# Retention of a two-layer decoder trunk: from a loop per head to one loop over 64 head and tile pairs

## The diff under test

Every head and tile pair gets a number n from 0 to 63 (head n // 16, tile n % 16), and one loop of 66 turns runs over all of them. In turn n stand the mixer of n - 1, V, scores and gate of n, and the transposes and output of n - 2. A rotary job is now eight matmuls, one half of q or k of one group G (16 groups over the four heads, four jobs each); one job stands in each turn, six jobs earlier than its number, so that the first six stand in the first FFN's last down projections. q and k of a group go to a ring of three buffers; DVE works on 512 columns at a time with one set of four buffers. V, gate, both halves of the output and the rotary jobs take banks 0, 1 and 5 in rotation. V and gate are matmuls of 512 columns, with weights stored as half tiles. The k transposes and scores share bank 7. The variance is turned into the inverse root by a power on POOL, and ACT makes the normalised y with a scale and a bias per row, so square root, reciprocal and DVE's pass go away; the row factors of q move into EPS (`c_rvec`). y has two buffers instead of three. The gain has two buffers, and SP loads the masks and the first gain before the first FFN ends. The second FFN's first two gate/up jobs stand in the last turn, and the first pair of weights in each FFN is used group by group.

The diff, cut:

```diff
+        for i in range(2):
+            half_tile(("rv", hh, i), ("odd_w_in", 0), i * 4, 2048 + hh * 512)
+        for i in range(2):
+            half_tile(("rg", hh, i), ("odd_w_in", 0), i * 4, 4096 + hh * 512)
...
+                if gi == 0 and li == 0:
+                    where = [(ci, g) for g in range(NG) for ci in range(2)]
+                else:
+                    where = [(ci, g) for ci in range(2) for g in range(NG)]
+                for ci, g in where:
+                    if gi > 0 or li > 0 or g not in begun:
+                        yield from gate_up(l, norm, gi, li, jp, ci, g)
...
+    def rotary(n):
+        r = n + 6
+        if r < 4 * NR:
+            yield ("rotary", r // 4, r % 4)
+            if r % 16 == 15:
+                yield ("used", [("rq", r // 16), ("rk", r // 16)])
+
+    def before_retention(t):
+        yield from np1.step()
+        if 8 <= t < 14:
+            yield from rotary(t - 14)
+
+    yield ("ffn", 0)
+    yield from ffn(0, npf, before_retention)
+    yield ("retention",)
+    for n in range(NT + 2):
+        if np1.n < T + 3:
+            yield from np1.step()
+        if n >= NT - T + 3:
+            yield from npg.step()
+        if 1 <= n <= NT:
+            yield ("ret_mix", n - 1)
+        if n < NT:
+            yield ("ret_v", n)
+            yield ("ret_qk", n)
+        if n == NT + 1:
+            for ci in range(2):
+                yield from gate_up(1, npg, 0, 0, 0, ci, 0, begin=True)
+        if n >= 2:
+            yield ("ret_flip", n - 2)
+        if 1 <= n <= NT:
+            yield ("ret_norm", n - 1)
+        if n < NT:
+            yield ("ret_g", n)
+            if n % T == T - 1:
+                yield ("used", [(nm, n // T, i) for nm in ("rv", "rg") for i in range(2)])
+        if n >= 2:
+            yield ("ret_out", n - 2, 0)
+        yield from rotary(n)
+        if n >= 2:
+            yield ("ret_out", n - 2, 1)
+            if (n - 2) % T == T - 1:
+                yield ("used", [("ro", (n - 2) // T, i) for i in range(2)])
 
     def final(t):
         yield ("final", t)
 
+    yield ("ffn", 1)
+    yield from ffn(1, npg, final, begun=(0,))
     yield ("final", T)
...
+    qT = [AR.b(2 * GS).rearrange("p (a s) -> p a s", a=2) for _ in range(3)]
+    kT = [AR.b(2 * GS).rearrange("p (a s) -> p a s", a=2) for _ in range(3)]
+    tt = [AR.f(GS) for _ in range(4)]
+    rnw = [AR.f(512), rnw_odd]
+    rvec = AR.f(16)
...
+        def bank_ret():
+            rot["ret"] += 1
+            return (0, 1, 5)[(rot["ret"] - 1) % 3]
...
+                pt = bk.take(pe, {"even": bank8, "ffn": bank2, "retention": lambda: 6}[stage](), "flip", p, t)
...
+                p = bk.take(pe, bank6() if stage == "ffn" else bank_ret(), "rotary", G_, part)
+                pe.wait_ge(*w_at(tag))
+                w = w_cols(tag)[:, :, (part % 2) * 128:(part % 2 + 1) * 128]
+                project(p[:, 0:GS], [w[:, k, :] for k in range(KD)], hn_cols(g), ("rotary", G_, part))
+                w_done[tag] = ("rotary", G_, part)
+            elif s[0] in ("ret_v", "ret_g"):
+                n = s[1]
+                hh, t = n // T, n % T
+                nm = "rv" if s[0] == "ret_v" else "rg"
+                p = bk.take(pe, bank_ret(), s[0], n)
+                pe.wait_ge(*bk.freed("flip", RT, t))
+                for i in range(2):
+                    pe.wait_ge(*w_at((nm, hh, i)))
+                    w_done[(nm, hh, i)] = (s[0], n)
+                project(p[:, :], hn_rows(t), [w_half((nm, hh, k // 4))[:, k % 4, :] for k in range(KD)], (s[0], n))
...
+                ps = bk.take(pe, 7, "ret_qk", n)
+                pe.wait_ge(rot_ok, rot_ok.at(G_, 1, 1))
+                if n % T < T - 1:
+                    for a in range(2):
+                        eng.transpose(out=ps[:, 128:256].bitcast(BF16)[:, a * 128:(a + 1) * 128], in_=k_[:, a, tsl], identity=ident[:])
+                project(ps[:, 0:128], [k_[:, a, tsl] for a in range(2)], [q_[:, a, tsl] for a in range(2)], ("ret_qk", n))
...
+                p = bk.take(pe, bank_ret(), "ret_out", n, half)
+                pe.wait_ge(*bk.freed("ry_flip", n))
...
+            elif s[0] == "ret_norm":
+                n = s[1]
+                bn = bnst[n % 2]
+                act.wait_ge(*bk.filled("r_o", n))
+                act.wait_ge(rstd_ok, rstd_ok.at(n))
+                if n > 0:
+                    act.wait_ge(ys_ok, ys_ok.at(n - 1))
+                yy = eng.activation(out=y1, in_=bk.of("r_o", n)[:, :], func=AF.Identity, scale=bn[:, 11:12], bias=bn[:, 12:13])
+                bk.release(yy, "r_o", n)
+            elif s[0] == "ret_g":
+                n = s[1]
+                act.wait_ge(*bk.filled("ret_g", n))
+                if n >= 2:
+                    act.wait_ge(ys_ok, ys_ok.at(n - 2))
...
+                dve.wait_ge(*bk.filled("rotary", G_, part))
+                if part % 2 == 0:
+                    if G_ > 0 or part > 0:
+                        dve.wait_ge(rot_ok, rot_ok.at(G_ if part else G_ - 1, 0 if part else 1, 1))
+                    eng.tensor_tensor(out=tt[0], in0=p[:, :], in1=cosT[:, al], op=ALU.mult)
+                    bk.release(eng.tensor_tensor(out=tt[2], in0=p[:, :], in1=sinT[:, al], op=ALU.mult), "rotary", G_, part)
+                else:
+                    rot_in.mark(eng.tensor_tensor(out=tt[1], in0=p[:, :], in1=sinT[:, al], op=ALU.mult), G_, part // 2)
+                    bk.release(eng.tensor_tensor(out=tt[3], in0=p[:, :], in1=cosT[:, al], op=ALU.mult), "rotary", G_, part)
...
+                var_ok.mark(eng.tensor_scalar(out=bn[:, 10:11], in0=bn[:, 9:10], scalar1=rvec[:, 4 + hh:5 + hh], scalar2=None, op0=ALU.add), n)
...
+            elif s[0] == "rotary" and s[2] % 2 == 1:
+                _, G_, part = s
+                dst = (qT if part == 1 else kT)[G_ % 3]
+                if G_ >= 3:
+                    pool.wait_ge(*bk.filled("r_o", 4 * G_ - 9))
+                pool.wait_ge(rot_in, rot_in.at(G_, part // 2))
+                rot_ok.mark(eng.tensor_tensor(out=dst[:, 0, :], in0=tt[0], in1=tt[1], op=ALU.subtract), G_, part // 2, 0)
+                pool.wait_ge(*bk.freed("rotary", G_, part))
+                rot_ok.mark(eng.tensor_tensor(out=dst[:, 1, :], in0=tt[2], in1=tt[3], op=ALU.add), G_, part // 2, 1)
...
+                pool.wait_ge(var_ok, var_ok.at(n))
+                pool_step.mark(eng.tensor_tensor(out=bn[:, 11:12], in0=bn[:, 10:11], in1=nst[:, 62:63], op=ALU.pow))
+                pool.wait_ge(pool_step, pool_step.n)
+                rstd_ok.mark(eng.tensor_scalar(out=bn[:, 12:13], in0=bn[:, 8:9], scalar1=bn[:, 11:12], scalar2=-1.0, op0=ALU.mult, op1=ALU.mult), n)
...
+            elif s[0] == "ret_norm":
+                n = s[1]
+                pool.wait_ge(*bk.freed("r_o", n))
+                pool.wait_ge(gs_ok, gs_ok.at(n))
+                if n >= 2:
+                    pool.wait_ge(*bk.filled("ry_flip", n - 2))
+                ys_ok.mark(eng.tensor_tensor(out=y_sb[n % 2], in0=y1, in1=gsb[n % 2], op=ALU.mult), n)
```

More of the change, by code:

```diff
@@ L21 @@
 NJ = 4 * NG
+NT = 4 * T
+NR = 4 * NG
 EPS = 1e-6
@@ L503, in project @@
                 mm = eng.matmul(out, lhsT=lhs[i], rhs=rhs[i], start=i == 0, stop=i == n - 1)
-            if use is not None:
-                bk.fill(mm, *use)
+            bk.fill(mm, *use)
         def flip(out, src, n, use):
@@ L516, in hn_rows @@
             return [hnT[:, k, t * 128:(t + 1) * 128] for k in range(KD)]
-        even = True
+        stage = "even"
         for s in order:
-            if s[0] == "ffn":
-                even = False
+            if s[0] in ("ffn", "retention"):
+                stage = s[0]
             elif s[0] == "flip":
                 _, p, t = s
-                pt = bk.take(pe, bank8() if even else bank2(), "flip", p, t)
+                pt = bk.take(pe, {"even": bank8, "ffn": bank2, "retention": lambda: 6}[stage](), "flip", p, t)
                 pe.wait_ge(ident_ok, ident_ok.at())
@@ L650, in tensor_program @@
             elif s[0] == "rotary":
-                _, hh, which, g = s
-                tag = ("r" + which, hh)
-                w = w_cols(tag)
+                _, G_, part = s
+                hh, g = G_ // 4, G_ % 4
+                tag = ("r" + "qk"[part // 2], hh)
                 pe.wait_ge(*bk.freed("flip", RT, g * TPG + TPG - 1))
-                for part in range(2):
-                    p = bk.take(pe, bank6(), "rotary", hh, which, g, part)
-                    pe.wait_ge(*w_at(tag))
-                    project(p[:, 0:GS], [w[:, k, part * 128:(part + 1) * 128] for k in range(KD)], hn_cols(g),
-                            ("rotary", hh, which, g, part))
@@ L711, in tensor_program @@
+                project(p[:, :], [yT[n % 2][:, j, :] for j in range(4)],
                         [w_rows(("ro", hh, j // 2))[:, j % 2, half * 512:(half + 1) * 512] for j in range(4)],
-                        ("ret_out", hh, t, half))
+                        ("ret_out", n, half))
     def scalar_program(eng):
```

(1 more changed line is left out.)

329 lines of the change are left out of this document (113 added, 216 removed).

## The program it belongs to

```python
qh = rotary(q...); kh = rotary(k...) * RET_HEAD_K ** -0.5
scores = einsum('bnihd,bnjhd->bnhij', qc, kc) * d_mat          # inside a chunk
o_intra = einsum('bnhij,bnjhv->bnihv', scores, vc)
...
def step(state, inp):                                          # from chunk to chunk
    qd, kd, vn = inp
    o = einsum('bchk,bhkv->bchv', qd, state)
    return chunk_decay * state + einsum('bchk,bchv->bhkv', kd, vn), o
...
o = o_intra + o_inter
y = (o - mean(o)) * rsqrt(var(o) + EPS) * norm_w * silu(g)     # per head and row
h = h + y @ odd_w_out                                          # sum over the four heads
```

## Baseline

| what | us |
|---|---|
| median of the runs (2023.35 to 2025.0) | 2024.84 |
| the profiled execution's own time | 2021.49 |
| its span on the slowest core, core 4 (all cores 2011.8 to 2019.9) | 2019.9 |
| PE busy | 1829.8 |
| DVE busy | 1025.0 |
| ACT busy | 603.4 |
| POOL busy | 602.2 |

### Its profile

How to read it: one execution, slowest core, us unless ns; L and a number is a source line. 1 busy time by engine, 2 the same in 40 slices (tenths; PEclk the granted TensorE clock), 3 DMA queues, 4 the chain that set the end, 5 groups by cost and what they waited for, 6 DMA issues and landing times.

```text
span 2019.9 us, 30505 instructions; the slowest of 8 cores (2011.8 to 2019.9 us)
## 1 busy us (share of the span) xinstructions
PE 1829.8 (91%) x10025; PEld 959.2 (47%) x10216; DVE 1025.0 (51%) x1972; ACT 603.4 (30%) x1034; POOL 602.2 (30%) x756
## 2 busy tenths in 40 slices
PE   5997788799999999998989979978877999999998
PEld 2443344444444444446636636645643444444443
DVE  3764355535343342576766756756664242413328
ACT  3234455410101101215614624623652101010113
POOL 5213445610000000365545546546544000000002
PEclk9998888999999999999989989989987999999999
DMA  9305002052222222130041041031003212122004
GB/s 216 90 1 84 1 1 43 1 89 38 39 40 50 36 41 48 22 53 12 1 70 21 1 68 22 1 62 39 2 1 63 36 28 42 25 49 42 1 1 167
DMA packets 23769, 83.15 MB, mean 41 GB/s; under 512 B 2880, under 2 KB 3136, under 8 KB 23616
## 3 DMA queue, kind: packets, MB, share of 16 engines
q0 software_dynamic: 16704, 60.82, 18.2%
q1 hardware_dynamic: 6624, 20.26, 3.0%
q10 hardware_dynamic: 288, 0.10, 0.0%
HBM read 133.60 MB, written 8.39 MB: 70 GB/s over the span
## 4 chain that ended last, share of the span: by engine, by line
PE 80%; issue 7%; DVE 6%; DMA 3%; ACT 3%; POOL 1%; SPq 0%; DVEq 0%; ACTq 0%; POOLq 0%; another core or an unknown queue 0%
PE pm L503 75%; DMA h<-x 2%; DVE h L842 2%; PE pm L509 2%; PE pm L690 1%; PE pm L696 1%; DVE hnT L862 1%; DMA wring<-wtiles 1%; DVE arena L1046 1%; PE pm L687 1%; POOL arena L1136 1%; ACT arena L764 0%; PE pm L576 0%; ACT arena L799 0%; PE pm L575 0%
## 5 line engine op out<-in xcount | busy, mean ns | idle before, releaser
L503 PE MATMUL pm<-hnT,wring 128*128 128x512 bf16 x3886 | 870.4, 383 | 14.3 <-DVE hnT L862 10.1
L503 PEld LDWEIGHTS pm<-hnT,wring 128*128 128x128 bf16 x3968 | 390.1, 99 | 482.1 <-issue 27.9
L503 PE MATMUL pm<-wring,arena 128*128 128x512 bf16 x2076 | 507.7, 392 | 95.0 <-DVE h L842 39.4
L842 DVE TENSOR_TENSOR h<-pm,h 128x512 f32<-128x512 f32 x448 | 306.2, 689 | 195.2 <-PE pm L503 194.2
L503 PEld LDWEIGHTS pm<-wring,arena 128*128 128x128 bf16 x2176 | 206.5, 99 | 348.7 <-issue 137.0
L964 DVE TENSOR_TENSOR arena<-pm,arena 128x512 bf16<-128x512 f32 x176 | 121.8, 692 | 462.3 <-PE pm L503 459.3
L503 PE MATMUL pm<-wring,hnT 128*128 128x256 bf16 (+1 forms) x2299 | 310.8, 295 | 13.1 <-DMA wring<-wtiles 7.0
L806 ACT ACTIVATE arena<-pm 128x512 f32<-128x512 f32 x176 | 105.1, 597 | 726.6 <-PE pm L503 726.6
L1096 POOL DMA_DIRECT2D wring<-wtiles x116 | 63.2, 554 | 706.2 <-PE pm L503 674.1
L503 PEld LDWEIGHTS pm<-wring,hnT 128*128 128x128 bf16 x2304 | 227.8, 101 | 76.8 <-issue 27.8
L1175 POOL TENSOR_TENSOR arena<-arena 128x512 f32<-128x512 f32 x64 | 81.3, 1270 | 140.3 <-ACT arena L823 140.3
(11 more groups left out here) (113 smaller groups left out, 1362.1 us busy)
## 6 DMA issues: line engine op xcount, KB each, us to landing
wring<-wtiles POOLq DMA_DIRECT2D x116, 512.0 KB, 7.7
h<-x SPq DMA_DIRECT2D x16, 512.0 KB, 34.1
out<-arena SPq DMA_DIRECT2D x16, 512.0 KB, 2.7
xn<-positions SPq DMA_DIRECT2D x4, 256.0 KB, 4.4
arena<-ret_norm_w SPq DMA_DIRECT2D x4, 256.0 KB, 3.1
arena<-norm_final_w SPq DMA_DIRECT2D x1, 512.0 KB, 6.2
smask<-c_smask SPq DMA_DIRECT2D x1, 256.0 KB, 39.6
arena<-hgrn_norm_w SPq DMA_DIRECT2D x1, 256.0 KB, 27.3
```

The source lines that it names most:

```text
L503: mm = eng.matmul(out, lhsT=lhs[i], rhs=rhs[i], start=i == 0, stop=i == n - 1)
L842: bk.release(eng.tensor_tensor(out=hs, in0=bk.of(*use)[:, :], in1=hs, op=ALU.add), *use)
```

## Measured

Change in run time: -6.6%.

The changed kernel takes 1890.0 us (median; 1889.3 to 1890.0), where the kernel before took 2024.1 beside it: a ratio of 0.9337, 95% interval 0.9319 to 0.9356. In some executions of either kernel the cores of one die show a lower granted clock and the time is some per cent longer (here in one of four, 2055.8 us); the times and ratios of this document are those of the others. The forecast was 1894 us. The profiled execution took 1889.26 us, against the 1890.8 that the sum gave for it.

What follows compares the result with a forecast made beforehand. PE, busy 91% of the span, was taken as the bound. The stage's 135.8 us above its floor, less 1.7 (drain) and 6.6 (hand-overs), plus 3.2 (first FFN's start), gave 130.7 us saved: 1894.1 us, range 1884 to 1940.

Steps and rivals of the forecast that it cites:

- The floor and the turn: Rewritten stage: PE floor 554.6 us; an iteration takes 8.43 us with a rotary job, 6.70 without.
- Hand-overs: Small PE waits between engines in the new loop: 0.1 us in each of 66 iterations, 6.6 us lost.
- The drain: End of the new loop: two waits like that of 0.8 remain, 1.7 us with their hand-overs.
- The first FFN's start: Gate/up jobs by group of rows need late norm transposes half as fast: 3.2 us gained outside the stage (0 to 3.2).
- The low clock: Old stage, mean granted clock 0.94: slow matmuls worth 42 us of the 135.8 above the floor.
- The width: V and gate as 512-column instead of 256-column matmuls: 64 x 0.04 = 2.6 us.
- DVE about 6 us a turn: VectorE's work in an iteration of the new loop: 4.8 to 7.6 us, taken as about 6, under 8.43.
- Rival 1: DVE sets the new loop's pace: 8.9 us an iteration instead of 8.43, 27 us more, 1921 us; chance 0.12.
- This gives PE nothing directly: ScalarE: removing the square root's table loads, 1.283 us each, gains PE no time directly, as PE waited for ACT so little.
- rival 2: ScalarE reloads its table after all, two loads an iteration: gate's bank late by 0.6 us, 38 us, 1932 us; chance 0.07.
- Wait (b): Three banks in rotation: the latest user is V, behind a residual add of 0.95 us, and is covered.
- Rival 4: Clock falls in the new loop after DVE-caused pauses of about 3 us: 8.4 us more per iteration, 2171 us; chance 0.06.

Runs made afterwards that it cites:

- e9: Changed kernel with the first FFN's first gate and up jobs back in the old order instead of group by group; ratio 0.9368 to the kernel before.
- e3: Changed kernel with two banks (0 and 1) in rotation instead of three; ratio 0.9437 to the kernel before.
- e5: Changed kernel with each head brought to its end before the next begins, 18 turns per head; ratio 0.9445 to the kernel before.
- e6: Changed kernel with the second FFN's norm steps directly ahead of the y transposes instead of at the turn's start; ratio 0.9493 to the kernel before.
- e1: Changed kernel with V and gate as matmuls of 256 columns again; ratio 0.9342 to the kernel before.
- e7: Kernel before the change with V and gate as 512-column matmuls, nothing else; ratio 1.0001 to the kernel before.
- e2: Changed kernel with one extra, unused square root on ScalarE per tile, so both table loads come back; ratio 0.9607 to the kernel before.

## Looking back

### Why the prediction held, point by point

- **The floor and the turn** came out: 8.43 and 6.70 us, clock 1.00, no table loads. The waits are 5.1 us, forecast were 1.7 at the drain plus 6.6 in hand-overs.
- **Hand-overs, 0.1 us in each of 66 turns: mis-sized.** They measured 0 in the steady turn. A queue with 2.3 us of slack hands over nothing late.
- **The drain, 1.7 us: mis-sized.** The two waits that I named are there (2 x 0.84), but beside them 1.1 before the last transposes, 1.8 at the second FFN's start, which I had written off with the old 91.2, and 0.5 in one turn. These 3.4 us and the 6.6 too many are opposite.
- **The first FFN's start, 3.2 us: low.** By e9's rows it is 3.0 of waits and 1.7 of low clock behind them, which the sum left out. With this 130.7 + 6.6 - 3.4 + 1.5 = 135.4, and the measured saving is 134.8. That the misses nearly cancel is luck.
- **The low clock, 42 us: mis-sized as a part.** All of it came back (1.00 in the stage), but the 42 were the remainder of a sum. In the trace of the kernel before 103 matmuls of 512 columns, 81 of 256 and 52 of 128 start in the stage while the granted clock is low; at 0.42 us instead of 0.2158 for 512 columns, and in proportion for the others, that is an estimate of 33 us. The other 9 are short pauses that the list of waits leaves out, as in e3. The total isn't touched. e5, e6 and the kernel with eight passes show the mechanism, a pause with 0.36 to 0.42 us per matmul behind it, but not behind every pause of 2 to 4 us.
- **The width, 2.6 us:** right as a part of the new loop (e1), but in the old kernel it was no part of PE's path: there the loop through DVE and ScalarE set 6.98 (e7). The sum wasn't hurt, as it took the whole stage over its floor.
- **DVE about 6 us a turn:** in the turn shown its queue is busy from 912.08 to 916.95 and for one more add of 0.69, 5.6. Rival 1's condition (7.6 us and five hand-overs) wasn't met.
- **"This gives PE nothing directly", of the table loads: wrong as a step.** One load a tile was part of the loop that set the old tile (what its removal alone gives there wasn't tried), and with two a turn the new loop is 55 us slower (e2), more than rival 2's 38.
- **Wait (b): wrong in its place.** I took V behind the residual add as the latest of the banks' users. In e2 and with five passes it is the second half of the output, which waits for the silu behind the normalised y, the place that rival 2 had named; in e3 it is the rotary job, for the same silu. In the changed kernel it wasn't late, so it cost nothing.
- **Rival 4 was possible and over-priced.** Of the kernels tried the one with eight extra passes makes DVE that late, and it is slower than the kernel before; but about nine matmuls a turn go slowly (9 x 0.19 = 1.7 us of PE), not a whole turn (8.4 us).

The gain has several parts that share their cover. Each single undoing gives back between 1 us (the width) and 55 (the table loads), and no single one the 134. How these parts would add up when undone together wasn't tried.

### What to carry to other kernels

Where PE looks nearly full in a steady tile, follow the bank it waits for round through the other engines: if the path closes on itself, the period is that loop's, and shortening PE's work gives nothing. Take a rewritten stage's gain as its whole time above the dense floor, then list for each bank how long before PE's need its last reader starts; that distance less the reader's own time, not busy shares, tells how much more the loop bears. Fill the longer pauses first, since here many of those of 2 us and more were paid a second time in clock.

### What the runs showed of the hardware that was not expected

- The length of a pause doesn't tell alone whether the clock falls behind it. In loops that are otherwise dense, one pause of 1.26 us in each turn of 9.86 never cost it; of e6's twelve pauses of 1.8 to 2.4 us five were followed by slow matmuls (two of the five with 0.84 us more of pause between); with one of 3.4 us in a turn of 13.70 the granted clock is 0.88, with nine matmuls of 0.40 us in most turns, yet 3.67 us at 922.09 in the same kernel cost nothing. What decides between them was not tried.
- The list of waits can miss much of a loss: with two banks it names 14 waits of 11.3 us, while each turn is at least 0.14 us longer and the time 20 us. The distance between the starts of two turns shows it.
